# A state-space scan with one mix per four heads of both directions, skip terms as diagonals, and transposes three tiles behind the projections

## The chip, the cores and the metric

One program runs on all 8 cores of a Trainium2 chip, each core on its own tokens (cores 0 and 1: a sample of 1024 latent tokens and one context sequence of 256; cores 2 to 7: five context sequences of 256), 1280 tokens to a core. No core waits for another. The metric is the time of the slowest core in microseconds. A core has five instruction queues: PE (TensorE, matrix products), ACT (ScalarE), DVE (VectorE), POOL (GpSimd, which also issues the weight loads) and SP (which issues the other transfers). They are joined by semaphores alone; each runs its own list strictly in order.

## What is computed

Four layers, each with a token mixer and a squared-ReLU MLP. Layers 0 and 2 have the mixer that the change touches, layers 1 and 3 a Fourier mixer. Cut to what matters here:

```python
proj = h @ w_in                       # z, x/B/C, dt
xbc = silu(centred_dwconv(xbc, conv_w, conv_b, n_seg))      # 3 taps along the tokens
# per direction (backward: everything flipped), chunks of 128 tokens, 32 heads in 4 groups
cs = cumsum(dt * A)
decay = exp(where(mask, cs[l] - cs[s], -inf))
CB = einsum("bclgn,bcsgn->bclsg", Cc, Bc)
y_diag = einsum("bclsg,bclsgr,bcsgr,bcsgrp->bclgrp", CB, decay, dtc, xc)
states = einsum("bclgn,bclgr,bclgrp->bcgrpn", Bc, decay_to_end * dtc, xc)
h = h * chunk_decay + states          # from chunk to chunk
y_off = einsum("bclgn,bcgrpn,bclgr->bclgrp", Cc, h_starts, exp(cs))
y = y_f + y_b + d_skip[:, None] * xs
out = rmsnorm(y * silu(z), norm_w) @ w_out
```

The final states of both directions are outputs too.

## The kernel before

All activations lie with features on the partitions and the core's 1280 tokens along the free axis, as 10 chunks of 128. A layer's mixer runs in stages.

**Tables and z.** PE makes the gate projections z(0) to z(5), each 8 k-tiles of three products (512, 512 and 256 columns). ACT and DVE make tables of the cumulated exponents meanwhile, which `heads` on PE transposes in six batches (up to four products of 128 columns each) through one PSUM buffer, PM[0]; DVE casts each out (L1243).

**Projections and convolution.** For each of 24 tiles (per group four of x, one of B, one of C) PE projects into PA[t % 2]; ACT applies the middle tap and the bias (`conv_open`, L971), DVE adds the outer taps (`conv`, two instructions of 1279 columns and small corrections at sequence edges), ACT applies SiLU (`conv_close`, L984). `to_tm` on PE then transposes the tile to tokens on partitions, in three batches set between the k-tiles of the projection two tiles later; the sixth tile of a group is the product of B and C instead (CBT). ACT copies the first two batches from PM, DVE the third (`tm`). z(6) and z(7) come after the last projection.

**State phase.** For each chunk and direction, POOL weights x (`weigh`, L367), DVE multiplies the running state HB[d] in PSUM by the chunk's decay (`state_decay`), PE adds the chunk's product (`state_add`), and ACT copies the state out: `state_start` into a slot `hst` before each decay, `state_keep` into H[d] after every second chunk, which SP stores. Group 0 runs through all ten chunks here, beside z(8) to z(15), both directions in turn.

**Scan.** 40 steps y, four groups of ten chunks. A step has four quarters u, each one direction and four heads. `seg` on PE builds the exponents in PSUM (four products of 128 columns, two of 512), ACT takes exp (`decay`, L1063), DVE multiplies by CBT (`mix`, 128x512), PE multiplies by x (`y_within`, four products of 64 output rows). `y_open` adds the skip term from xD, which POOL computes for each step (L395); `y_before` and DVE's `scale_before` bring in the states, `y_close` adds them, and DVE's `gate` multiplies by silu(z). `weight` multiplies by the norm's weight in three parts a group, `gated_squares` sums squares. Beside group g, the states of group g + 1 run, chunk k in step k, both directions.

**Tail.** After the last gate ACT and PE make the inverse norm, PE broadcasts it in three products, and then the output projection starts.

The order on each engine is the order of the loops in the code; no scheduler changes it. All DVE products have line L1126 (`tt`), all products of PE L430 (`mm`), most copies of ACT L844.

## Time and profile before

| what | us |
|---|---|
| median of 3 runs | 3024.95 (3024.6 to 3226.36) |
| profiled execution | 3027.71, span of its slowest core (7) 3025.9 |
| the cores' spans | 3012.7 to 3025.9, mean granted clock 0.940 to 0.944 |
| PE busy | 2539.8 (84%) |
| DVE busy | 1174.6 (39%) |
| ACT busy | 1025.0 (34%) |
| POOL busy | 533.9 (18%) |

The chain of work that ended last is 70% PE, 10% ACT, 8% DVE, 4% DMA and 8% time in which no wait is seen. The mixer that is changed runs from about 106 to 775 us and from 1590 to 2216 us. A row of a timeline gives start, duration, engine, line, operation, tiles, shapes, count, and in brackets how long the engine had been idle and who ended that. Starts are those of the first instruction of the row.

### The profile page before, as it was taken

The page shows a single profiled execution, that of the slowest core. Times are in us where ns is not written, and L with a number is a line of the kernel's source. Part 1 is how long each engine was busy: PE and PEld are TensorE (multiplying, and loading weights), DVE is VectorE, ACT ScalarE, POOL GpSimd, SP SyncE. Part 2 cuts the span into 40 slices and gives each one's busy share as a digit, 9 for nine tenths or more (in the row PEclk, how much of TensorE's full clock was granted, in tenths as well). Part 3 has the DMA queues.
Part 4 walks back from the last instruction along what each step waited for, and adds up shares of the span by engine and source line. Part 5 has one row for each costly group of instructions (what it writes and reads, how often), then busy time and mean ns, then how long its engine had stood idle before and what let it go on. Part 6 is the DMA issues. An engine that isn't in the chain of part 4 may idle for free.

```text
span 3025.9 us, 45262 instructions; the slowest of 8 cores (3012.7 to 3025.9 us)
## 1 busy us (share of the span) xinstructions
PE 2539.8 (84%) x17006; PEld 1345.0 (44%) x17006; DVE 1174.6 (39%) x1624; ACT 1025.0 (34%) x1307; POOL 533.9 (18%) x542
## 2 busy tenths in 40 slices
PE   0588788887799969899977888888989996979996
PEld 0344444444355524355534444444435552435553
DVE  0366288842332131332123645887333212133202
ACT  0556455530421041522033655655142103142201
POOL 1001444301112100011200015442002210001110
PEclk9799899998799989899988998999989998989998
DMA  9234421107699940299952435111339994025562
GB/s 176 33 49 52 67 71 65 54 25 92 70 115 118 100 93 1 28 117 116 145 78 35 46 52 86 61 54 40 53 49 113 117 100 98 1 28 63 59 60 77
DMA packets 415664, 215.90 MB, mean 71 GB/s; under 512 B 189792, under 2 KB 395744, under 8 KB 415456
## 3 DMA queue, kind: packets, MB, share of 16 engines
q0 software_dynamic: 391840, 151.28, 45.7%
q1 hardware_dynamic: 23616, 61.74, 6.0%
q8 instruction: 144, 2.36, 0.3%
q14 instruction: 64, 0.52, 0.1%
HBM read 332.78 MB, written 31.46 MB: 120 GB/s over the span
## 4 chain that ended last, share of the span: by engine, by line
PE 70%; ACT 10%; issue 8%; DVE 8%; DMA 4%; DVEq 0%; ACTq 0%; POOL 0%; POOLq 0%; SPq 0%
PE pa L430 65%; PE pm L430 5%; DVE arena L1126 4%; DVE arena L1123 2%; DMA arena<-ada_w 2%; ACT arena L865 2%; ACT arena L854 2%; ACT arena L984 2%; ACT arena L1063 1%; DMA arena<-ssd_w_out 1%; DVE arena L1182 1%; ACT arena L844 1%; ACT arena L859 0%; ACT arena L857 0%; DVE arena L1337 0%
## 5 line engine op out<-in xcount | busy, mean ns | idle before, releaser
L430 PE MATMUL pa<-arena 128*128 128x512 bf16 (+3 forms) x14426 | 2385.7, 324 | 226.1 <-DVE arena L1126 93.0
L430 PEld LDWEIGHTS pa<-arena 128*128 128x128 bf16 (+1 forms) x14426 | 1230.6, 100 | 1320.8 <-issue 484.1
L1126 DVE TENSOR_TENSOR arena<-arena 128x512 bf16<-128x512 bf16 (+5 forms) x568 | 419.9, 748 | 533.6 <-ACT arena L888 391.3
L430 PE MATMUL pm<-arena 128*128 128x2 bf16 (+3 forms) x2580 | 239.3, 216 | 236.1 <-DMA arena<-ada_w 71.2
L1123 DVE SCALAR_TENSOR_TENSOR arena<-pa,arena 128x1279 f32<-128x1279 f32 (+2 forms) x160 | 202.4, 1282 | 593.6 <-PE pa L430 505.0
L854 ACT ACTIVATE arena<-arena 128x1280 bf16<-128x1280 f32 x72 | 86.9, 1262 | 803.0 <-PE pa L430 799.2
L888 ACT ACTIVATE arena<-pa 128x1280 f32<-128x1280 f32 x128 | 158.4, 1237 | 412.2 <-PE pa L430 412.2
L430 PEld LDWEIGHTS pm<-arena 128*128 128x128 bf16 x2580 | 130.7, 100 | 335.8 <-issue 299.6
L1063 ACT ACTIVATE arena<-pa 128x512 bf16<-128x512 f32 x320 | 190.8, 598 | 249.5 <-PE pa L430 239.1
L1126 DVE TENSOR_TENSOR arena<-pa,arena 128x512 bf16<-128x512 f32 (+2 forms) x304 | 196.0, 645 | 145.9 <-PE pa L430 145.3
L844 ACT ACTIVATE arena<-pm 128x512 bf16<-128x512 f32 (+2 forms) x370 | 210.1, 595 | 125.0 <-PE pm L430 124.8
L1123 DVE SCALAR_TENSOR_TENSOR arena<-arena 128x256 f32<-128x256 f32 (+3 forms) x210 | 173.9, 878 | 173.3 <-ACT arena L859 107.4
L343 POOL DMA_DIRECT2D arena<-mlp_w x128 | 129.6, 1013 | 565.1 <-PE pa L430 523.7
L343 POOL DMA_DIRECT2D arena<-ada_w x96 | 84.2, 880 | 820.4 <-PE pm L430 608.5
L367 POOL TENSOR_TENSOR arena<-arena 128x512 bf16<-128x512 bf16 x160 | 168.1, 1057 | 298.8 <-PE pm L430 283.5
L1126 DVE TENSOR_TENSOR pm<-pm,arena 128x512 f32<-128x512 f32 x160 | 110.0, 691 | 67.6 <-ACT arena L844 67.1
L343 POOL DMA_DIRECT2D arena<-ssd_w_in x50 | 43.7, 874 | 461.5 <-PE pa L430 381.1
L865 ACT ACTIVATE arena<-arena 128x1024 bf16<-128x1024 f32 (+1 forms) x128 | 99.0, 821 | 24.1 <-DVE arena L1123 22.7
L395 POOL TENSOR_TENSOR arena<-arena 128x512 bf16<-128x512 bf16 x80 | 84.1, 1051 | 117.0 <-PE pa L430 117.0
L971 ACT ACTIVATE arena<-pa,arena 128x1280 f32<-128x1280 f32 x48 | 68.1, 1418 | 58.1 <-PE pa L430 58.1
L984 ACT ACTIVATE arena<-arena 128x1280 bf16<-128x1280 f32 x48 | 60.5, 1261 | 5.6 <-DVE arena L1126 5.6
L945 ACT ACTIVATE arena<-pa 128x1280 bf16<-128x1280 f32 x32 | 39.1, 1235 | 66.5 <-PE pa L430 66.4
(36 smaller groups left out, 285.4 us busy)
## 6 DMA issues: line engine op xcount, KB each, us to landing
arena<-mlp_w POOLq DMA_DIRECT2D x128, 512.0 KB, 8.9
arena<-ada_w POOLq DMA_DIRECT2D x96, 512.0 KB, 7.9
st_out<-arena SPq DMA_DIRECT2D x80, 256.0 KB, 2.0
arena<-ssd_w_in POOLq DMA_DIRECT2D x32, 512.0 KB, 6.2
arena<-xT SPq DMA_DIRECT2D x16, 640.0 KB, 7.7
arena<-ssd_w_out POOLq DMA_DIRECT2D x16, 512.0 KB, 11.9
arena<-dftA SPq DMA_DIRECT2D x16, 512.0 KB, 6.8
x_spill<-arena SPq DMA_DIRECT2D x8, 640.0 KB, 7.8
```

What stands on the lines that cost most here:

```text
L343: pool.dma_start(out=dst, in_=src.rearrange("(k p) n -> p k n", p=128)).then_inc(S[w], tick(w, by=16))
L367: pool.tensor_tensor(out=h8(xwt[d][k % 2]), in0=h8(x_tm[g][:, c, :]), in1=perhead(wst, d, c, g), op=ALU.mult).then_inc(S["xw"], tick("xw", ...
L395: pool.tensor_tensor(out=h8(xD[y % 2]), in0=h8(x_tm[g][:, k, :]), in1=d_bc[:, g * 8:(g + 1) * 8].unsqueeze(2).to_broadcast([128, 8, 64]), ...
L430: return pe.matmul(out, lhsT, rhs, start=start, stop=stop, skip_group_check=True)
L844: return act.activation(out=out, in_=in_, func=AF.Copy)
L854: act.activation(out=sqb[k % 2], in_=src[:, k, :], func=AF.Square).then_inc(S["sq"], tick("sq", q, k))
L865: ins = act.activation(out=hT[:, k, r0:r1], in_=tmpf[k % 2][:, r0:r1], func=AF.Identity, bias=mb[:, b_off + k, u:u + 1])
L888: act.activation(out=rt[ft % 2], in_=PA[ft % 2][:, 0:T], func=AF.Relu).then_inc(S["rt"], tick("rt", i, ft))
L984: act.activation(out=out, in_=cvb[t % 2], func=AF.Silu).then_inc(S["cvs"], tick("cvs", j, t))
L1063: act.activation(out=LT[u % 2], in_=SEG[u % 2], func=AF.Exp).then_inc(S["lt"], tick("lt", j, u))
L1123: return dve.scalar_tensor_tensor(out=out, in0=in0, scalar=scalar, in1=in1, op0=op0, op1=op1)
L1126: return dve.tensor_tensor(out=out, in0=in0, in1=in1, op=op)
```

## The change

**Mixes.** LT and MT are 1024 wide: both directions of four heads. `decay` still takes exp of 512 columns at a time, and one `mix` of 1024 follows two of them. `y_within` makes, for each head, one product with diagD (the identity times the head's skip weight, made by POOL once a group) and one for each direction; `y_open` and xD go.

**States.** Direction 1 runs ten chunks ahead of the scan, direction 0 two, across the group borders. A chunk that starts a sequence (`fresh`) has no copy, decay, or product with the state; a loaded state is decayed straight from its SBUF copy (`loaded`). In a step PE places one state product after `y_before(y + 1, 0)` and one ahead of `y_close`.

**Stages before.** The table transposes are set between the k-tiles of z(5) and alternate two buffers. x tiles have three buffers, and a tile's transposes come three tiles behind its projection, after k-tiles 2, 4 and 7; those of tiles 21 and 22 between the k-tiles of z(6) and z(7).

**Tail.** The norm's weight is applied after the last gate, 16 instructions of 1280 columns, and the first output tile takes them k-tile by k-tile; the broadcasts of the inverse norm come after that tile.

In the diff, the old bodies of the loops over steps are left out, as they stand above.

```diff
-        xTt = [alloc("xTt%d" % q, T, BF16) for q in range(2)]
+        xTt = [alloc("xTt%d" % q, T, BF16) for q in range(3)]
+        hst = [place("hst%d" % q, R1 + q * 1024, 512, BF16) for q in range(13)]
-        Hin = [alloc("Hin%d" % d, 512, F32) for d in range(2)]
+        Hin = [alloc("Hin0", 512, F32), place("Hin1", R1 + 13 * 1024, 512, F32)]
-        LT = [alloc("LT%d" % q, 512, BF16) for q in range(2)]
-        MT = [alloc("MT%d" % q, 512, BF16) for q in range(4)]
+        LT = [alloc("LT%d" % q, 1024, BF16) for q in range(2)]
+        MT = [alloc("MT%d" % q, 1024, BF16) for q in range(2)]
-        xD = [alloc("xD%d" % q, 512, BF16) for q in range(2)]
+        diagD = [alloc("diagD%d" % q, 1024, BF16, "p (h l) -> p h l", h=8) for q in range(2)]
-        hst_at = [R1 + q * 1024 for q in range(20)] + [late + q * 1024 for q in range(4)]
-        hst = [place("hst%d" % q, o, 512, BF16) for q, o in enumerate(hst_at)]
...
+        def chunk_of(d, n):
+            return n % 10 if d == 0 else NCH - 1 - n % 10
+        def fresh(d, n):
+            return chunk_of(d, n) == (8, 9)[d]
+        def loaded(d, n):
+            return chunk_of(d, n) == (0, 7)[d]
+        def step_of(d, y):
+            return y if d == 0 else 10 * (y // 10) + 9 - y % 10
...
+                def weigh(d, n):
+                    g, c = n // 10, chunk_of(d, n)
+                    if n >= 2:
+                        pool.wait_ge(S["hb"], at("hb", j, d, n - 2))
+                    pool.tensor_tensor(out=h8(xwt[d][n % 2]), in0=h8(x_tm[g][:, c, :]), in1=perhead(wst, d, c, g),
+                                       op=ALU.mult).then_inc(S["xw"], tick("xw", j, d, n))
+                def skip_diagonal(g):
+                    if g >= 2:
+                        pool.wait_ge(S["Y"], at("Y", j, 10 * (g - 2) + 9))
+                    pool.tensor_tensor(out=diagD[g % 2], in0=ident.unsqueeze(1).to_broadcast([128, 8, 128]),
+                                       in1=d_bc[:, g * 8:(g + 1) * 8].unsqueeze(2).to_broadcast([128, 8, 128]),
+                                       op=ALU.mult).then_inc(S["dg"], tick("dg", j, g))
...
+                skip_diagonal(0)
                 for y in range(40):
+                    if y < 30:
+                        weigh(1, y + 10)
+                    if y < 38:
+                        weigh(0, y + 2)
+                    if y in (5, 15, 25):
+                        skip_diagonal(y // 10 + 1)
...
+                def heads(u):
+                    w, (c0, n4) = u // 3, QUADS[u % 3]
+                    if u >= 2:
+                        pe.wait_ge(S["hlT"], at("hlT", j, u - 2))
+                    else:
+                        pe.wait_ge(S["cumv"], at("cumv", j, u))
+                    if u in (0, 3):
+                        pe.wait_ge(S["tabv"], at("tabv", j, "hl%d" % w))
+                    for q in range(n4):
+                        ins = mm(PM[u % 2][:, q * 128:(q + 1) * 128], (cshl, nuhl)[w][:, c0 + q, :], ident, q == 0, True)
+                    ins.then_inc(S["hl_tr"], tick("hl_tr", j, u))
+                def heads_between(ki):
+                    if ki >= 2:
+                        heads(ki - 2)
-                z(5)
+                z(5, heads_between)
...
-                        if t >= 2 and ki in (3, 5, 6):
-                            to_tm(t - 2, (3, 5, 6).index(ki))
+                        if t >= 3:
+                            to_tm_between(t - 3, ki)
+                def to_tm_between(t, ki):
+                    if ki in (2, 4, 7):
+                        to_tm(t, (2, 4, 7).index(ki))
...
+                def state_add(d, n):
+                    pe.wait_ge(S["xw"], at("xw", j, d, n))
+                    if not fresh(d, n):
+                        pe.wait_ge(S["kc"], at("kc", j, d, n))
+                    elif n:
+                        pe.wait_ge(S["ho"], at("ho", j, d, n - 1))
+                    mm(HB[d], B_tm[n // 10][:, chunk_of(d, n), :], xwt[d][n % 2], fresh(d, n), False).then_inc(
+                        S["hb"], tick("hb", j, d, n))
+                z(6, lambda ki: to_tm_between(21, ki))
+                z(7, lambda ki: to_tm_between(22, ki))
                 to_tm(23)
-                state_open(0)
-                for k in range(NCH):
-                    if k < 8:
-                        z(8 + k)
-                    for d in (1, 0):
-                        state_add(0, k, d)
+                state_open()
+                for n in range(NCH):
+                    if n < 8:
+                        z(8 + n)
+                    state_add(1, n)
+                    if n >= 8:
+                        state_add(0, n - 8)
...
+                def y_within(v):
+                    y, hq = v // 2, v % 2
                     g, c = y // 10, y % 10
+                    if hq == 0:
+                        if y >= 2:
+                            pe.wait_ge(S["yg"], at("yg", j, y - 2))
+                        if c == 0:
+                            pe.wait_ge(S["dg"], at("dg", j, g))
+                        elif y == 1:
+                            pe.wait_ge(S["sz"], at("sz", j, 15))
+                    pe.wait_ge(S["mt"], at("mt", j, v))
                     for hh in range(4):
                         hl = hq * 4 + hh
                         p0 = (hl % 2) * 64
+                        out = YB[y % 2][p0:p0 + 64, (hl // 2) * 128:(hl // 2 + 1) * 128]
+                        xh = x_tm[g][:, c, hl * 64:(hl + 1) * 64]
+                        mm(out, xh, diagD[g % 2][:, hl, :], hl < 2, False)
+                        for d in range(2):
+                            ins = mm(out, xh, MT[v % 2][:, d * 512 + hh * 128:d * 512 + (hh + 1) * 128], False, False)
...
                 seg(1)
                 y_before(0, 1)
                 for y in range(40):
...
+                    seg(4 * y + 2)
+                    seg(4 * y + 3)
+                    y_within(2 * y)
+                    if y < 39:
+                        y_before(y + 1, 0)
+                    if y < 30:
+                        state_add(1, y + 10)
+                    if y < 39:
+                        seg(4 * y + 4)
+                        seg(4 * y + 5)
+                    y_within(2 * y + 1)
+                    if y >= 2:
+                        gated_squares(y - 2)
+                    if y < 39:
+                        y_before(y + 1, 1)
+                    if y < 38:
+                        state_add(0, y + 2)
+                    y_close(y)
                 gated_squares(39)
-                pe.wait_ge(S["gst"], at("gst", j))
-                for b, (r0, r1) in enumerate(RANGES):
-                    if b == 2:
-                        pe.wait_ge(S["gcp"], at("gcp", j, 0))
-                    mm(PM[b % 2][:, 0:r1 - r0], shin[32 * b:32 * b + 32, :], gr[32 * b:32 * b + 32, 0:r1 - r0],
-                       True, True).then_inc(S["gbc"], tick("gbc", j, b))
                 for ot in range(8):
                     if i == 0 and ot >= 5:
                         if ot == 5:
...
-                        pe.wait_ge(S["yn"], at("yn", j, 39))
+                    if ot == 1:
+                        pe.wait_ge(S["gln"], at("gln", j))
                     if ot >= 2:
                         pe.wait_ge(S["to"], at("to", j, ot - 2))
-                    linear(ot % 2, wv, 0, 16, 0, ygT, True, True).then_inc(S["wo"], tick("wo", j, ot))
+                    linear(ot % 2, wv, 0, 16, 0, ygT, True, True, ("yn", j) if ot == 0 else None).then_inc(
+                        S["wo"], tick("wo", j, ot))
                     release(n, "wo", j, ot)
+                    if ot == 0:
+                        pe.wait_ge(S["gst"], at("gst", j))
+                        for b, (r0, r1) in enumerate(RANGES):
+                            if b == 2:
+                                pe.wait_ge(S["gcp"], at("gcp", j, 0))
+                            mm(PM[b % 2][:, 0:r1 - r0], shin[32 * b:32 * b + 32, :], gr[32 * b:32 * b + 32, 0:r1 - r0],
+                               True, True).then_inc(S["gbc"], tick("gbc", j, b))
...
                 for y in range(40):
...
+                    decay(4 * y + 2)
+                    decay(4 * y + 3)
+                    if y <= 30:
+                        state_keep(1, y + 9)
+                    if y < 30:
+                        state_start(1, y + 10)
+                    if y < 39:
+                        decay(4 * y + 4)
+                        decay(4 * y + 5)
+                        state_keep(0, y + 1)
+                    if y < 38:
+                        state_start(0, y + 2)
+                    if y:
+                        gated_squares(y - 1)
...
+                def mix(v):
+                    g, c = v // 20, v // 2 % 10
+                    dve.wait_ge(S["lt"], at("lt", j, 2 * v + 1))
+                    if v >= 2:
+                        dve.wait_ge(S["ydone"], at("ydone", j, v - 2))
+                    tt(MT[v % 2].rearrange("p (h l) -> p h l", h=8), LT[v % 2].rearrange("p (h l) -> p h l", h=8),
+                       CBT[g][:, c, :].unsqueeze(1).to_broadcast([128, 8, 128]), ALU.mult).then_inc(
+                           S["mt"], tick("mt", j, v))
...
                 for y in range(40):
...
+                    mix(2 * y + 1)
+                    if y < 30:
+                        state_decay(1, y + 10)
+                    if y:
+                        gate(y - 1)
+                    if y < 39:
+                        scale_before(y + 1, 0)
+                        mix(2 * y + 2)
+                    if y < 38:
+                        state_decay(0, y + 2)
+                    if y < 39:
+                        scale_before(y + 1, 1)
                 gate(39)
-                weight(39)
+                dve.wait_ge(S["yg"], at("yg", j, 39))
+                for k in range(16):
+                    if k == 12:
+                        dve.wait_ge(S["sqg"], at("sqg", j, 39, 1))
+                    elif k == 0:
+                        dve.wait_ge(S["sqg"], at("sqg", j, 29, 1))
+                    dve.tensor_scalar(out=ygT[:, k, :], in0=ygT[:, k, :], scalar1=normw[:, k:k + 1],
+                                      scalar2=None, op0=ALU.mult).then_inc(S["yn"], tick("yn", j, k))
```

PE in the convolution stage, from one projection's start into its fourth k-tile. pm is the transposes' target, pa the projection's. Before:

```order
L430 MATMUL pa<-arena 128x512 [waits s_w3,s_cvv]
L430 MATMUL pa<-arena 128x512
L430 MATMUL pa<-arena 128x256
L430 MATMUL pa<-arena 128x512 x2
L430 MATMUL pa<-arena 128x256
L430 MATMUL pa<-arena 128x512 x2
L430 MATMUL pa<-arena 128x256
L430 MATMUL pa<-arena 128x512 x2
L430 MATMUL pa<-arena 128x256
L430 MATMUL pm<-arena 128x128 [waits s_cvs,s_tma]
L430 MATMUL pm<-arena 128x128 x3
```

Now:

```order
L457 MATMUL pa<-arena 128x512 [waits s_w4,s_cvv]
L457 MATMUL pa<-arena 128x512
L457 MATMUL pa<-arena 128x256
L457 MATMUL pa<-arena 128x512 x2
L457 MATMUL pa<-arena 128x256
L457 MATMUL pa<-arena 128x512 x2
L457 MATMUL pa<-arena 128x256
L457 MATMUL pm<-arena 128x128 [waits s_cvs,s_tma]
L457 MATMUL pm<-arena 128x128 x3
```

The first batch comes after three k-tiles instead of four, and belongs to the tile three back.

PE in a step of the scan. pm is the running state, 64x128 are the products of y_within, 128x128 and 128x512 of pa a seg, and the lone 128x512 is y_before. Before, from the second seg of a step to its first state product:

```order
L430 MATMUL pa<-arena 128x128 [waits s_lt]
L430 MATMUL pa<-arena 128x128 x3
L430 MATMUL pa<-arena 128x512 x2
L430 MATMUL pa<-arena 64x128 [waits s_mt]
L430 MATMUL pa<-arena 64x128 x3
L430 MATMUL pa<-arena 128x128 [waits s_lt]
L430 MATMUL pa<-arena 128x128 x3
L430 MATMUL pa<-arena 128x512 x2
L430 MATMUL pa<-arena 64x128 [waits s_mt]
L430 MATMUL pa<-arena 64x128 x3
L430 MATMUL pm<-arena 128x512 [waits s_xw,s_kc]
L430 MATMUL pa<-arena 128x512 [waits s_hbf,s_yo]
```

Now, from the first seg of a step:

```order
L457 MATMUL pa<-arena 128x128 [waits s_lt]
L457 MATMUL pa<-arena 128x128 x3
L457 MATMUL pa<-arena 128x512 x2
L457 MATMUL pa<-arena 128x128 [waits s_lt]
L457 MATMUL pa<-arena 128x128 x3
L457 MATMUL pa<-arena 128x512 x2
L457 MATMUL pa<-arena 64x128 [waits s_yg,s_mt]
L457 MATMUL pa<-arena 64x128 x11
L457 MATMUL pa<-arena 128x512 [waits s_hbf,s_yo]
L457 MATMUL pm<-arena 128x512 [waits s_xw,s_kc]
L457 MATMUL pa<-arena 128x128 [waits s_lt]
L457 MATMUL pa<-arena 128x128 x3
```

Before, the first state product of a step stood behind three seg; now it stands behind two, and the other two seg of the step follow it.

ACT in two steps of the scan. L1063 and L1082 are the exponents; copies that wait for s_hb and s_st_h are state_keep, the others state_start. Before:

```order
L1063 ACTIVATE arena<-pa 128x512 [waits s_seg,s_mt] x3
L844 ACTIVATE arena<-pm 128x512 [waits s_hb,s_st_h1]
L844 ACTIVATE arena<-pm 128x512 [waits s_hb,s_ob]
L1063 ACTIVATE arena<-pa 128x512 [waits s_seg,s_mt]
L844 ACTIVATE arena<-pm 128x512 [waits s_hb,s_st_h0]
L844 ACTIVATE arena<-pm 128x512 [waits s_hb,s_ob]
L1063 ACTIVATE arena<-pa 128x512 [waits s_seg,s_mt] x2
```

Now:

```order
L1082 ACTIVATE arena<-pa 128x512 [waits s_seg,s_mt] x2
L874 ACTIVATE arena<-pm 128x512 [waits s_hb,s_st_h1]
L874 ACTIVATE arena<-pm 128x512 [waits s_hb,s_ob]
L1082 ACTIVATE arena<-pa 128x512 [waits s_seg,s_mt] x2
L874 ACTIVATE arena<-pm 128x512 [waits s_hb,s_st_h0]
L874 ACTIVATE arena<-pm 128x512 [waits s_hb,s_ob]
```

Keep and start now follow pairs of exponents; before, each pair of copies followed a single one.

## Rows read from the trace of the kernel before

**Rows 1.** Busy time by stage (stretch, length, busy us of each engine, PEclk, DMA share, GB/s).

```profile
160.00:307.00 147.00, 125.73 (x826) 70.02 (x824) 93.87 (x144) 89.26 (x93) 13.98 (x16) 0.99 0.43 51
371.00:657.00 286.00, 237.85 (x2257) 130.76 (x2256) 221.16 (x381) 157.81 (x278) 99.08 (x95) 0.98 0.21 55
1852.35:2135.60 283.25, 236.55 (x2257) 130.39 (x2257) 219.98 (x380) 157.81 (x278) 99.07 (x95) 0.98 0.20 54
```

**Rows 2.** Waits of PE from 160 to 307 us (total, times, longest).

```profile
PE pm L430 <- ACT arena L984: 17.4, 21, 0.9
```

**Rows 3.** Timeline, two tiles of the convolution stage.

```profile
205.24 1.42 ACT L971 ACTIVATE arena<-pa,arena 128x1280 f32<-128x1280 f32 x1 [0.65 <-PE pa L430]
...
208.42 1.55 DVE L1123 SCALAR_TENSOR_TENSOR arena<-pa,arena 128x1279 f32<-128x1279 f32 x1
...
211.11 1.42 ACT L971 ACTIVATE arena<-pa,arena 128x1280 f32<-128x1280 f32 x1 [0.65 <-PE pa L430]
```

**Rows 4.** Chain of waits in group 3 of the scan (start, us, what).

```profile
643.68 1.04 PE pa L430 x7
...
644.86 0.61 ACT arena L1063
...
645.63 0.06 DVE arena L1126
...
645.97 0.69 DVE arena L1126
...
646.80 1.04 PE pa L430 x7
```

**Rows 5.** Timeline, table transposes and first projection.

```profile
152.26 0.39 PE L430 MATMUL pm<-arena 128*128 128x128 bf16 x4
...
158.95 7.33 PE L430 MATMUL pa<-arena 128*128 128x512 bf16 x28
```

**Rows 6.** Groups of DVE by shape (busy, mean ns, idle before).

```profile
L1126 DVE TENSOR_TENSOR pm<-pm,arena 128x512 f32<-128x512 f32 x160 | 110.0, 691 | 67.6 <-ACT arena L844 67.1 <-issue 0.3
...
L1126 DVE TENSOR_TENSOR arena<-pa,arena 128x1280 f32<-128x1280 f32 x16 | 23.9, 1491 | 143.6 <-PE pa L430 143.6
```

**Rows 7.** Chain of waits, eight k-tiles of z at full clock.

```profile
318.62 4.33 PE pa L430 x24
```

**Rows 8.** Timeline, last conv_open and the opening of the states.

```profile
299.15 1.42 ACT L971 ACTIVATE arena<-pa,arena 128x1280 f32<-128x1280 f32 x1 [0.65 <-PE pa L430]
...
318.03 0.59 PE L430 MATMUL pm<-arena 128*128 128x512 bf16 x2 [0.68 <-DVE arena L1281]
```

**Rows 9.** Timeline, group 1 of the scan: mixes, copies, POOL.

```profile
417.79 1.08 ACT L844 ACTIVATE arena<-pm 128x512 f32<-128x512 f32 x2
...
418.63 0.41 DVE L1126 TENSOR_TENSOR arena<-arena 128x512 bf16<-128x512 bf16 x1
...
424.64 1.04 POOL L367 TENSOR_TENSOR arena<-arena 128x512 bf16<-128x512 bf16 x1 [1.09 <-PE pm L430]
424.86 1.10 DVE L1126 TENSOR_TENSOR arena<-arena 128x512 bf16<-128x512 bf16 x1 [1.03 <-ACT arena L1063]
```

**Rows 10.** Timeline, end of the state phase: copy and decay.

```profile
361.39 0.60 ACT L844 ACTIVATE arena<-pm 128x512 bf16<-128x512 f32 x1 [0.38 <-PE pm L430]
...
362.09 0.70 DVE L1126 TENSOR_TENSOR pm<-pm,arena 128x512 f32<-128x512 f32 x1 [0.28 <-ACT arena L844]
```

**Rows 11.** Timeline, last gate, first broadcast, first output tile.

```profile
656.94 0.69 DVE L1126 TENSOR_TENSOR arena<-pa,arena 128x512 bf16<-128x512 f32 x1
...
661.22 2.08 PE L430 MATMUL pm<-arena 32*128 32x512 f32 x4 [1.56 <-ACT arena L1105]
...
665.21 1.03 PE L430 MATMUL pa<-arena 128*128 128x512 bf16 x2
```

**Rows 12.** Busy time in two stretches of the scan.

```profile
491.00:494.40 3.40, 1.21 (x13) 0.65 (x11) 3.40 (x7) 1.31 (x3) 1.00 (x1) 0.99 0.20 77
494.40:497.80 3.40, 3.40 (x21) 1.67 (x18) 2.32 (x5) 2.17 (x4) 0.83 (x1) 0.51 0.21 80
```

More of the change, by code:

```diff
@@ new lines, in store @@
+                def store(d, n):
+                    if n % 2:
+                        g, c, sto = n // 10, chunk_of(d, n), "st_h%d" % d
+                        sp.wait_ge(S["ho"], at("ho", j, d, n))
+                        sp.dma_start(out=st_d[c // 2, j, d][:, g * 512:(g + 1) * 512], in_=H[d]).then_inc(
+                            S[sto], tick(sto, j, n, by=16))
+                load(0, 0)
+                load(1, 0)
+                for n in range(9):
+                    store(1, n)
+                    if n == 3:
+                        load(1, 1)
@@ L296, in states @@
+                load(0, 1)
+                for y in range(40):
+                    if y <= 30:
+                        store(1, y + 9)
+                    if y < 39:
+                        store(0, y + 1)
+                    if y % 10 == 3 and y < 20:
+                        load(1, y // 10 + 2)
+                    if y % 10 == 9 and y < 20:
+                        load(0, y // 10 + 2)
+                    if y % 10 == 9:
+                        gy = y // 10
                         sp.wait_ge(S["Y"], at("Y", j, 10 * gy + 9))
@@ L1315, in scale_before @@
                 def scale_before(y, d):
+                    if (y, d) not in befores:
+                        return
                     g, c = y // 10, y % 10
```

394 lines of the change are left out of this document (131 added, 263 removed).

## The prediction

> **What bounds the kernel now.** I read the busy times by stage first, in the two layers that have a scan. From 160 to 307 us (projections and convolution) TensorE (PE) is busy 125.7 of 147 us; from 371 to 657 us (the scan) 237.9 of 286.0, in the second such layer 236.6 of 283.25 [rows 1]. MLP and Fourier layers aren't touched. Then the waits: in the convolution stage PE waits for ScalarE's SiLU (L984), 21 times for 17.4 us, 0.83 each [rows 2]. The timeline shows the period there: conv_open of one tile starts at 205.24, of the next at 211.11, 5.87 us [rows 3]. In the scan VectorE is busy 221.2 of 286 us. Its chain of waits gives the delays that I use for everything below [rows 4]: PE's start of y_before and seg to the exponent 1.18 us (0.22 for the product of 512 columns, 0.96 for seg), exponent to mix 0.77, mix to the next VectorE instruction 0.34, that one's start to the waiting PE 0.83. They add to 3.12 without a rest, and after them the same product comes again (646.80): the chain, not a busy engine, sets the half step of group 3. Groups 0 to 2 then take (284.6 - 10 x 6.24)/30 = 7.4 us a step.
>
> **The convolution stage.** (a) The six batches of table transposes stand alone between z(5) and the first projection: 152.26 to 158.95, 6.7 us [rows 5]. They move between the k-tiles of z(5) and cost their own 1.1 us there (four batches at 0.22, two at 0.11, by their columns); VectorE's casts of 0.69 [rows 6] end before PE asks for the buffer again, as two alternate. 5.6 us saved. The first 28 products after them took 7.33 us at the half clock [rows 5]; 24 take 4.33 at the full one [rows 7], so 28 take 5.05: another 2.3. (b) Three tiles back the SiLU is long done: 17.4 us of waits go. What is late next? Projection t+2 waits for VectorE's second tap of tile t, which ends 208.42 + 1.55 - 205.24 = 4.73 us behind conv_open's start [rows 3]; the next projection with its transposes takes 5.87 - 0.83 = 5.05, so PE stays the bound, with 0.2 us to spare after a hand-over of 0.14. VectorE's cast of the third batch falls into the 1.4 us of conv_open. (c) From the last conv_open at 299.15 to state_open at 318.03 are 18.9 us [rows 8]. Now tiles 21 and 22 ride inside z(6) and z(7). Laid out from that conv_open: z(6) ends at 5.0; its last batch waits for ScalarE (conv_close 23 ends 6.6, the copy 7.2) until 7.3; z(7) ends 12.3, sz(7) 13.5, tile 23's copies 14.1 and 14.6, VectorE's 15.05, state_open 15.2. 3.7 saved. Together 29.0 us a layer.
>
> **The state phase** under z(8) to z(15): each tile has one state product of 0.22 us instead of two: 8 x 0.22 = 1.7 saved. The copies and decays there stay covered by z's 4.33 us; without z each chunk would show its copy and decay, over 1.4 us.
>
> **The scan.** PE's work hardly changes: four seg a step stay (0.65 each, 1536 columns at 4.33 us for 10240 [rows 7]), 16 small products of y_within become 24, four of y_open go. The 160 mixes of 512 become 80 of 1024. A mix takes 0.41 us where POOL is silent [rows 9]; I take 0.67 for 1024, twice 0.41 less one fixed part of 0.16, which is what 0.69 us for 512 and 1.49 for 1280 fp32 elements leave over [rows 6]. The ends are 0.67 and 0.82. POOL's product of 1.04 us stretches a mix beside it to 1.10 [rows 9]; POOL loses 40 such products. In the Trainium skill (SBUF — State Buffer, section on the single rule) a VectorE product with both inputs in SBUF and a GpSimd instruction lock each other out; by that rule alone the scan would gain, and the two rows agree. In my schedule no mix meets one: POOL starts right behind a state product, when VectorE gates and scales from PSUM.
>
> What decides is where the state product went. Before, the decay and state_add of a step stood one to two seg behind the copy. Now PE's order is seg, seg, y_within, y_before, **state_add**, seg, seg; ScalarE copies the state behind both exponents, VectorE decays it behind the mix of both. So each half step is one serial loop: state_add 0.22, first seg 0.66, second seg to its exponent 0.96, to the mix 0.77, mix to decay 0.59 (0.67 less 0.08, as 0.34 follows a mix of 0.42), decay to PE 0.83: 4.03 us [rows 4]. In even steps the state is also kept: exponent, keep and start follow at 0.49 (two copies take 1.08 [rows 9]), then copy to decay 0.70 (361.39 to 362.09 [rows 10]) and 0.83: 0.22 + 0.66 + 0.96 + 0.49 + 0.49 + 0.70 + 0.83 = 4.35. PE has 2.5 us of work in it and stands 1.6 to 1.9. y_close adds 0.45 (1024 columns) to the second half: steps of 8.51 and 9.15.
> - Groups 0 to 2: 15 x (8.51 + 9.15) = 264.9. In six steps a fresh state needs only the keep (3.07 instead of 4.35): -7.7. In six the decay reads the loaded state: -1.9. 255.3.
> - Group 3 has only direction 0: the first half is PE's own 2.27 (two seg 1.31, y_within 0.74, y_before 0.22), then 0.66 + 0.96 + 0.77 + 0.59 + 0.83, and 0.67 for product and close: 6.75; with keep 7.07; fresh 5.8. 4 x 6.75 + 3 x 7.07 + 5.8 = 54.0. The last two steps have no state product: 5.1 and 4.3.
> - The first step still follows a long wait and starts slowly: 2.
>
> Sum 320.7 us against a mean of 284.6 [rows 1]: **+36.1 a layer**. The weighting by normw leaves the scan, but frees only VectorE, which now waits. skip_diagonal (some 2 us of POOL, four times) is covered by POOL's idle time; without it PE's first product of a group would wait that long.
>
> **The tail.** From gate(39) at 656.94 to the out projection at 665.21 are 8.3 us [rows 11]. Now PE may start when the squares are done, some 2.4 us behind gate(39), since each k-tile's weighting (about 0.5) is shorter than its three products (0.54). The broadcasts (661.22 to 665.21, 4.0 [rows 11]) come between output tiles 0 and 1: 8.3 - 2.4 - 4.0 = 1.9 saved.
>
> **Sum:** 2 x (36.1 - 29.0 - 1.7 - 1.9) = +7.0 on the profiled execution's 3027.7. The median of the runs stands 2.8 lower: **3032 us**.
>
> **Rivals.** *The loop does not bind* (faster). If decays came before PE asks, a step would be PE's own 4 x 0.66 + 2 x 0.74 + 4 x 0.22 + 0.45 = 5.4 us: 40 x 5.4 = 217, 68 less than now, and with the 33 saved elsewhere 2 x 101 less: 2825. It passes 2% faster from half steps of about 3.6 us. For it: VectorE's load falls most. Against it: the order on three engines, and that the same delays are the whole half step of group 3 now. Chance 0.15.
>
> *The clock falls in the scan* (slower). From 491.0 to 494.4 PE was busy 1.21 of 3.4 us behind one wait, and the next stretch ran at 0.51 [rows 12]. The new scan has stretches of 1.6 to 1.9 us without work, sixty and more a layer. At the half clock the seg and state_add of a half step add 1.3 us: 2 x 60 x 1.3 = 156 at most. PE would then hardly idle, and the clock should return, so at most half of it: 3110. It passes 2% slower (3085) from a third. Against it: my idles are shorter than that row's 2.2. The Trainium skill (TensorE: Matmul & The Clock Gate, section on the second failure mode) says that short, frequent idles between groups of products can make the clock swing to and fro; [rows 12] are a single fall. Chance 0.16.
>
> *The convolution gain is smaller*: VectorE's 0.2 us of slack is used up and tiles take 5.3, +5 a layer; a mix of 0.82 adds 5 more. It stays inside 2%.
>
> **Numbers.** Chances: forecast 0.69, faster rival 0.15, slower one 0.16. 2%, 60 us, is about what runs of this kernel can tell from no change. My own case runs 3005 to 3065 (0.1 us more in each loop is 6 a layer). The range takes in the near ends of both rivals: 2985 to 3095.
>
> **What would show it.** Conv_open's period 5.05 (right) or 5.87. The scan 321 us, with PE waiting for VectorE's decay some 50 times a layer, 1.6 to 1.9 us each. A granted clock in the scan of 0.95 or more; lower is the slower rival. A scan of 220 to 260 us is the faster one. The prediction falls if state products find their decay done, or if the idles halve the clock.

## The result and the profile after

The changed kernel takes 3057.1 us (four runs, 3051.5 to 3061.5), before 3024.8: a ratio of 1.0106, with a 95% interval of 1.007 to 1.0141. That is 1.1% slower, inside 2%, and inside my range of 2985 to 3095; but I had forecast 0.2%. Here and below a ratio leaves out runs in which one die ran at a lower clock than the other, and so do the medians.

The page of the changed kernel's slowest core (line 457 is what was line 430, 1145 was 1126, 1082 was 1063, 874 was 844, 1000 was 971):

```profile
span 3049.6 us, 44616 instructions; the slowest of 8 cores (3033.0 to 3049.6 us)
...
PE 2506.4 (82%) x17234; PEld 1351.8 (44%) x17234; DVE 1049.4 (34%) x1368; ACT 1007.9 (33%) x1275; POOL 464.5 (15%) x470
...
L457 PE MATMUL pm<-arena 128*128 128x2 bf16 (+3 forms) x2568 | 234.1, 212 | 368.6 <-DVE pm L1145 197.7
```

TensorE (PE) is busy 33 us less, VectorE 125 less, and the kernel is slower: it waits more. The last row says where. Before its products into PM (the state products among them) PE stood idle 197.7 us for VectorE's decay, in both layers.

The convolution stage, PE's waits (total, times, longest), and ScalarE's timeline of two tiles, to hold against [rows 2, 3]:

```profile
PE pm L457 <- ACT arena L874: 3.6, 2, 2.8
PE pm L457 <- DVE arena L1300: 1.1, 2, 0.7
PE pa L457 <- DVE arena L1142: 0.9, 2, 0.6
```

```profile
204.43 1.42 ACT L1000 ACTIVATE arena<-pa,arena 128x1280 f32<-128x1280 f32 x1 [1.36 <-PE pa L457]
...
209.03 1.42 ACT L1000 ACTIVATE arena<-pa,arena 128x1280 f32<-128x1280 f32 x1 [1.06 <-PE pa L457]
```

The 21 waits of 17.4 us are gone. The tiles' period, 5.87 in that pair of rows before, is 4.60 here and 4.97 on the mean (114.3 us over 23 periods; before 133.6, 5.81); I had said 5.05.

The scan (stretch, length, busy us of PE, PEld, DVE, ACT, POOL, then granted clock, DMA share, GB/s), first exponent to last in either layer, and PE's waits in the first, to hold against [rows 1]:

```profile
333.60:668.00 334.40, 231.22 (x2359) 135.05 (x2359) 160.08 (x250) 160.26 (x279) 76.40 (x71) 0.94 0.20 51
1822.90:2156.60 333.70, 229.32 (x2359) 134.16 (x2359) 160.05 (x250) 159.98 (x279) 76.38 (x71) 0.94 0.20 51
```

```profile
PE pm L457 <- DVE pm L1145: 94.3, 61, 2.1
PE pa L457 <- DVE arena L1145: 7.9, 7, 3.1
```

61 waits of 1.55 us for VectorE's decay: I had said some 50 of 1.6 to 1.9. The granted clock is 0.94, before 0.97 on this measure, and below the 0.95 that I had named as the bound to the slower rival. One half step in the timeline of all engines, without a kept state:

```profile
385.91 0.38 PE L457 MATMUL pm<-arena 128*128 128x512 bf16 x1 [1.04 <-DVE pm L1145]
...
387.09 1.25 ACT L1082 ACTIVATE arena<-pa 128x512 bf16<-128x512 f32 x2 [2.31 <-PE pa L457]
...
388.51 0.69 DVE L1145 TENSOR_TENSOR arena<-arena 128x1024 bf16<-128x1024 bf16 x1 [1.57 <-ACT arena L1082]
...
389.12 0.69 DVE L1145 TENSOR_TENSOR pm<-pm,arena 128x512 f32<-128x512 f32 x1
...
389.96 0.38 PE L457 MATMUL pm<-arena 128*128 128x512 bf16 x1 [0.62 <-DVE pm L1145]
...
392.74 1.08 ACT L874 ACTIVATE arena<-pm 128x512 f32<-128x512 f32 x2
...
394.84 0.46 PE L457 MATMUL pm<-arena 128*128 128x512 bf16 x1 [1.96 <-DVE pm L1145]
```

State product 385.91, exponents 387.09, mix 388.51, decay 389.12, state product again 389.96: 4.05 us, and 4.03 was forecast. The next half step has the two copies (392.74) and y_close in it: 4.88, forecast 4.80.

Sums by stage, as means of the eight cores and both layers of the profiled runs, per layer:

| stretch | before | after | change | forecast |
|---|---|---|---|---|
| first SiLU of z to first conv_open | 41.9 | 34.4 | -7.5 | -7.9 |
| first to last conv_open | 133.6 | 114.3 | -19.3 | -17.4 |
| last conv_open to first exponent | 67.8 | 63.5 | -4.3 | -5.4 |
| first to last exponent | 285.7 | 331.5 | +45.8 | +36.1 |
| last exponent to the MLP's first relu | 130.3 | 127.8 | -2.5 | -1.9 |

That is +12 a layer, +24 in all; forecast +7. The scan is where it differs.

### The profile page after: what moved, and what is told of

It is laid out like the page before. It is cut to its first block, busy times and chain, and to the rows that moved or that the text cites. A ratio compares the mean times of both kernels' runs of the same rounds, so it can differ in the third digit from the quotient of the medians.

```text
span 3049.6 us, 44616 instructions; the slowest of 8 cores (3033.0 to 3049.6 us)
## 1 busy us (share of the span) xinstructions
PE 2506.4 (82%) x17234; PEld 1351.8 (44%) x17234; DVE 1049.4 (34%) x1368; ACT 1007.9 (33%) x1275; POOL 464.5 (15%) x470
## 4 chain that ended last, share of the span: by engine, by line
PE 71%; ACT 12%; DVE 8%; issue 5%; DMA 4%; ACTq 0%; DVEq 0%; POOL 0%; POOLq 0%; SPq 0%
PE pa L457 66%; PE pm L457 5%; ACT arena L1082 3%; DVE pm L1145 3%; DVE arena L1142 3%; DMA arena<-ada_w 2%; ACT arena L874 2%; ACT arena L884 2%; ACT arena L895 2%; DVE arena L1145 1%; DMA arena<-ssd_w_out 1%; DVE arena L1201 1%; ACT arena L1097 0%; ACT arena L889 0%; ACT arena L887 0%
## 5 line engine op out<-in xcount | busy, mean ns | idle before, releaser
L1145 DVE TENSOR_TENSOR arena<-arena 128x1024 bf16<-128x1024 bf16 (+4 forms) x408 | 333.1, 829 | 746.9 <-ACT arena L918 390.1
L457 PE MATMUL pm<-arena 128*128 128x2 bf16 (+3 forms) x2568 | 234.1, 212 | 368.6 <-DVE pm L1145 197.7
L1082 ACT ACTIVATE arena<-pa 128x512 bf16<-128x512 f32 x320 | 190.2, 597 | 347.9 <-PE pa L457 338.9
L385 POOL TENSOR_TENSOR arena<-arena 128x512 bf16<-128x512 bf16 x160 | 167.4, 1050 | 562.7 <-PE pm L457 541.8
L874 ACT ACTIVATE arena<-pm 128x512 bf16<-128x512 f32 (+3 forms) x354 | 202.9, 592 | 80.3 <-PE pm L457 77.8
L1145 DVE TENSOR_TENSOR arena<-pa,arena 128x512 bf16<-128x512 f32 (+2 forms) x288 | 179.6, 643 | 131.7 <-PE pa L457 117.5
L1145 DVE TENSOR_TENSOR pm<-pm,arena 128x512 f32<-128x512 f32 x128 | 88.9, 695 | 75.9 <-ACT arena L874 75.4
L1204 DVE CAST arena<-pa 128x1280 bf16<-128x1280 f32 x8 | 11.9, 1491 | 110.2 <-PE pa L457 110.2
```

Of the source, the lines that this page charges most:

```text
L385: pool.tensor_tensor(out=h8(xwt[d][n % 2]), in0=h8(x_tm[g][:, c, :]), in1=perhead(wst, d, c, g), op=ALU.mult).then_inc(S["xw"], tick("xw", ...
L457: return pe.matmul(out, lhsT, rhs, start=start, stop=stop, skip_group_check=True)
L874: return act.activation(out=out, in_=in_, func=AF.Copy)
L1082: act.activation(out=LT[v % 2][:, d * 512:(d + 1) * 512], in_=SEG[d], func=AF.Exp).then_inc(S["lt"], tick("lt", j, u))
L1145: return dve.tensor_tensor(out=out, in0=in0, in1=in1, op=op)
```

## The experiments

My theory was the **loop**: state product, exponents, mix, decay and state product stand in series, and nothing else sets the half step. Its rivals: the **half clock** lengthens the scan, another **engine** binds it, or the convolution's gain is **given back**. Diffs are against the changed kernel unless it is said otherwise.

**1. The convolution part alone**, on the kernel before: tables inside z(5), three buffers, transposes three tiles back, nothing of the scan.

> Before's scan, with the table transposes between the matmuls of z(5), three xTt buffers and the transposes three tiles behind, and nothing else. In the changed kernel's trace these parts moved the first conv_open by -9.5 us (162.4 to 152.9), the 24 conv_opens by -19.0 and -19.6, and the stretch from the last conv_open to the first exponent by -3 to -6. Theory 'the stages add up': about -32 per layer, so 2955 to 2970 us, ratio about 0.979. Rival 'the gain is given back': the scan of before starts with less of its weighting done, or the weights of the next projections arrive late, and the total is above 2990.

Measured 2968.2 us, ratio 0.981 (0.9796 to 0.9825). The scan stayed at 286.2 and 284.2 us. So 58 us of gain are real, and the changed kernel is 89 above this one.

**2. The other parts alone:** the changed kernel with before's convolution stage; and before with only the tables moved into z(5).

> The changed kernel's scan, state phase and tail on before's convolution stage. Theory 'the parts add up': the changed kernel is 88.9 above e1_conv_alone, so this comes out 86 to 92 above before, 3111 to 3118; by my forecast's terms it would be 2 x (36.1 - 1.7 - 1.9) = 65, 3090. Rival 'the parts interact' (a later start of the scan changes its clock or weighting): more than 6 away from 3114.

> The kernel before with the table transposes between the matmuls of z(5) (alternating buffers), everything else as before. Theory 'the two parts of the stage add up': the first conv_open comes 9.4 us earlier per layer (162.4 to 153.0 in e1_conv_alone; my forecast for this part was 5.6 + 2.3 = 7.9), total 16 to 19 below before's 3025; the transposes' part of e1_conv_alone is then the rest, 39 to 42. Rival 'the half clock of the first projections is not saved but moved': only 5.6 a layer, 11 below before.

Measured 3117.1, ratio 1.03 (1.0279 to 1.032); PE waits there 17.4 us for the SiLU in 21 waits, as in [rows 2]. The parts add up: this one is +90 against the runs of before beside it, experiment 1 -58, together +32, as the changed kernel. The tables alone: 3015.0, ratio 0.9961 (0.9946 to 0.9977), 12 us. The number is the rival's, its reason is not: the first conv_open comes 7.4 us a layer earlier on the mean (41.9 to 34.5 behind the first SiLU), and on every core the time at half clock in that stretch fell from 17.1 to 10.2 us, so half clock was saved there; and of those 15 us 1.3 went again in the scans (287.5 and 285.2 us on the mean, 0.7 and 0.6 longer). My 9.4 was a bad reading: it compared start times, and those hold what came before the mixer too.

**3. TensorE's state product behind the next exponents' products.**

```diff
                     if y < 39:
                         y_before(y + 1, 0)
-                    if y < 30:
-                        state_add(1, y + 10)
                     if y < 39:
                         seg(4 * y + 4)
                         seg(4 * y + 5)
+                    if y < 30:
+                        state_add(1, y + 10)
...
```

(The product of direction 0 likewise, from the end of a step to behind the first two seg of the next.)

> The changed kernel with only TensorE's order altered: each state_add issued after the next two exponent matmul groups (seg) and not ahead of them. Theory 'loop': in the changed kernel each half step is state_add, seg, exp, mix, decay and again state_add, 4.05 to 4.88 us at full clock, with 128 waits of 3.2 us average at that matmul in the chain of waits. With seg issued ahead of it the loop is open, TensorE's own work of 5.4 to 5.9 us per step or the 6.5 us that the steps of group 3 take (measured: no backward state_add there) is next, and 30 steps per layer of 8.8 become 6.0 to 6.5: -70 to -85 per layer, total 2880 to 2920. Rival 'half clock or the other engines bound the step': total within 20 us of the changed kernel's 3057.

Measured 2863.3, ratio 0.9464 (0.945 to 0.9479). The scan, and PE's waits in it:

```profile
332.70:568.50 235.80, 210.83 (x2359) 123.62 (x2359) 179.06 (x250) 158.44 (x280) 78.93 (x71) 0.99 0.38 74
```

```profile
PE pm L457 <- DVE pm L1145: 12.8, 29, 0.6
PE pa L457 <- DVE arena L1145: 11.2, 21, 3.4
```

Same instructions, same counts (2359 products), 98.6 us less in this scan, and a total 17 us below the range that I expected. The loop was the bound, and the place of the state products in one engine's order made it.

VectorE is busy 179.1 us here and 160.1 in the changed kernel, with the same 250 instructions. The mixes are the difference: on core 0 in the first layer, 63 of the 79 mixes in the trace run beside a product of POOL and take 1.06 us on the mean; the others take 0.69. In the changed kernel 3 of 79 do. Where the state product goes also decides what POOL's weighting meets.

**4. Copies and decays ahead of exponents and mixes**, TensorE's order kept; first ScalarE's loop, then VectorE's (direction 0 likewise).

```diff
                 for y in range(40):
+                    if y <= 30:
+                        state_keep(1, y + 9)
+                    if y < 30:
+                        state_start(1, y + 10)
                     decay(4 * y + 2)
                     decay(4 * y + 3)
...
+                    if y < 30:
+                        state_decay(1, y + 10)
                     mix(2 * y + 1)
...
```

> The changed kernel with TensorE's order kept, and on ScalarE the copies of a state (state_keep, state_start) issued ahead of the two exponents of the half step, on VectorE state_decay ahead of the mix. Theory 'loop': what the copies and the decay wait for was done half a step or more before, so state_add finds its state decayed and no longer waits for the mix; the loop is open from its other side and the total comes out near e2_add_late, 2880 to 2930. Rival 'the mix and not the decay paces': the decay (0.8 us) now stands in front of the mix, the exponents behind the copies, and the total stays at 3040 or above.

Measured 2844.0, ratio 0.9399 (0.9383 to 0.9415): the scan takes 228.8 us. The loop opens from this side too, and the total is 36 us below the range that I expected. On core 0 in the first layer 36 of 79 mixes run beside a product of POOL and take 0.75 us, against experiment 3's 63 and 1.06. That this is why the scan is 8 us shorter than there was not tested.

```profile
332.40:561.20 228.80, 211.15 (x2359) 125.16 (x2359) 159.33 (x250) 159.10 (x279) 86.42 (x71) 0.99 0.31 75
```

**5. Only the kept states' copies ahead of the exponents**, `state_start` still behind them.

> The changed kernel with ScalarE's copies of kept states (state_keep) issued ahead of the two exponents, state_start still behind them, VectorE and TensorE as changed. Theory 'loop, with the path over two copies in every other step': half steps with a kept state (4.25 to 4.43 and 4.88 at full clock) fall to those without (4.05 and 4.50), since the mix path of 4.03 binds again; 0.2 to 0.4 in each of 30 a layer, -6 to -11 a layer at full clock, the total 3037 to 3047. Rival 'it opens the loop': as in e4_decay_early, below 2950. Rival 'the two copies do not matter': the same half steps and 3052 or more.

Measured 3018.8, ratio 0.9975 (0.9963 to 0.9987): 38 us below the changed kernel, more than the 10 to 20 that I expected. The timeline of TensorE, three half steps:

```profile
382.37 0.38 PE L457 MATMUL pm<-arena 128*128 128x512 bf16 x1 [1.11 <-DVE pm L1145]
...
386.87 0.38 PE L457 MATMUL pm<-arena 128*128 128x512 bf16 x1 [1.58 <-DVE pm L1145]
...
390.92 0.38 PE L457 MATMUL pm<-arena 128*128 128x512 bf16 x1 [0.62 <-DVE pm L1145]
...
395.42 0.38 PE L457 MATMUL pm<-arena 128*128 128x512 bf16 x1 [1.58 <-DVE pm L1145]
```

4.50, 4.05, 4.50: all are now half steps without a keep, as expected. Step by step two more things show. The half steps that lead to a fresh state's product, 3.07 and 3.29 us in the changed kernel at full clock, fell to 2.31 and 2.53: the keep behind both exponents had held them. And the time at half clock fell from 20 to 41 us a scan to 7 to 24. The scan lost 19.1 us on the mean (331.5 to 312.4): 9.6 in the steps of groups 0 to 2 at full clock, inside the 6 to 11 that I expected; about 5 by the clock; 3.4 in group 3 and 1.2 in the first step, which I had left out.

**6. Zeros in TensorE's idle time.** Matmuls of zeros ahead of each state product, added into the open bank.

```diff
+                def fill(y):
+                    for _ in range((6, 2)[y % 2]):
+                        mm(YB[y % 2], zeros_b, cb[:, 0:512], False, False)
...
+                    fill(y)
                     if y < 30:
                         state_add(1, y + 10)
```

> The changed kernel with matmuls of zeros (128x512, 0.22 us each, added into the open YB bank, so nothing changes in it) issued ahead of every state_add of the scan: 6 in steps of even number, where TensorE waits 1.96 us there, 2 in steps of odd number, where it waits 0.62 to 1.04. They lie in TensorE's idle time. Theory 'clock': the changed kernel's scan spends 25 to 41 us of each layer at half clock (before: 11 to 14), and these half steps are 7 to 12 us longer in all than the same ones at full clock; with the idle time filled the half clock goes (under 10 us per scan) and the total falls by 15 to 25, to 3032 to 3042. Rival 'the half clock costs nothing in a scan that waits on the loop': the granted clock rises and the total stays within 5 of 3057. Rival 'the filler delays the loop': both stay or the total rises by up to 0.2 per half step, +30.

> e3_fill with the matmuls of zeros in groups 0 to 2 only. In e3_fill group 3 took 71.9 us against the changed kernel's 64.7, since TensorE waits for no state product in half of its half steps and the zeros were added to its own work there; groups 0 to 2 took 261.5 at full clock against 263 to 270 in the changed kernel, by core. Theory 'half clock costs about 5 us a layer on the mean core and up to 8 on the slowest': group 3 goes back to 64.7, the total falls from e3_fill's 3055.8 by 14, to 3038 to 3045, 12 to 19 below the changed kernel's 3057. Rival 'half clock costs nothing': groups 0 to 2 give back elsewhere and the total stays at 3052 to 3060.

With zeros everywhere: 3055.8, ratio 1.0103 (1.0086 to 1.0119), no change in the total. With zeros in groups 0 to 2: 3043.9, ratio 1.0082 (1.0055 to 1.0109), too near the changed kernel's interval to decide by itself. The traces do decide. Scan of the second kind, its slowest core:

```profile
336.20:662.50 326.30, 267.85 (x2599) 146.51 (x2599) 160.14 (x250) 160.49 (x280) 76.46 (x71) 0.99 0.20 53
```

The clock is 0.99 and the scan takes 324.7 to 326.3 us on all cores and in both layers, 326.0 on the mean. In the changed kernel it took 326.7 (the core with the least time at half clock) to 334.4 (the one with the most), 331.5 on the mean. In the first kind, groups 0 to 2 were as short (261.6), but my zeros stood on the path in group 3 (71.9 us instead of 64.7) and hid it. So the zeros gain 5.5 us a layer.

That is less than the half clock costs, since the zeros cost something themselves. One group of the changed kernel ran at full clock throughout (core 5); below it the one with the most half clock (core 6, first layer), and the first one's counterpart with zeros:

```profile
1906.80:1992.50 85.70, 55.24 (x605) 32.55 (x603) 42.16 (x66) 42.44 (x74) 22.70 (x22) 1.00 0.15 53
```

```profile
422.30:514.80 92.50, 63.54 (x605) 36.79 (x603) 42.24 (x66) 42.42 (x74) 22.70 (x22) 0.89 0.15 50
```

```profile
1909.40:1996.20 86.80, 72.39 (x684) 38.89 (x682) 42.19 (x66) 42.41 (x75) 22.69 (x22) 1.00 0.16 53
```

85.7 us without zeros, 86.8 with them. The half steps that lead to a fresh state's product show why; first the changed kernel's, then the one with zeros:

```profile
485.43 0.38 PE L457 MATMUL pm<-arena 128*128 128x512 bf16 x1 [1.96 <-DVE pm L1145]
...
488.50 0.38 PE L457 MATMUL pm<-arena 128*128 128x512 bf16 x1 [0.60 <-ACT arena L874]
```

```profile
484.55 0.38 PE L457 MATMUL pm<-arena 128*128 128x512 bf16 x1 [0.67 <-DVE pm L1151]
...
488.15 0.38 PE L457 MATMUL pm<-arena 128*128 128x512 bf16 x1
```

3.07 us became 3.60 (and 3.29 became 3.83 in the other direction): six products of zeros are more than the 0.60 us of idle time there, and no wait is left. The usual half steps have the same length in both. Summed over the 29 steps behind the first, from instances at full clock, groups 0 to 2 take 248.6 us without zeros and 251.7 with them, and the changed kernel took 257.4. So the half clock costs it 8.8 us a layer; the zeros take that away and cost 3.1.

**7. The mix split in two**, the first under the second exponent; and the same with the zeros.

```diff
+                    for d in range(2):
+                        dve.wait_ge(S["lt"], at("lt", j, 2 * v + d))
...
+                        ins = tt(MT[v % 2][:, hd].rearrange("p (h l) -> p h l", h=4), LT[v % 2][:, hd].rearrange("p (h l) -> p h l", h=4),
+                                 CBT[g][:, c, :].unsqueeze(1).to_broadcast([128, 4, 128]), ALU.mult)
+                    ins.then_inc(S["mt"], tick("mt", j, v))
```

> The changed kernel with each mix of 1024 issued as two of 512, the first as soon as its own exponent is done (so under the second exponent), both into the same MT buffer, one signal behind the second. Theory 'loop': of the half step only the second mix of 0.41 us remains in place of 0.67 to 0.69, so 0.26 less in each of some 60 half steps a layer: -31 in all, 3022 to 3032. It also tests the size of the mix in my sum (0.59 from mix to decay). Rival 'the fixed part of one more instruction and its semaphore eat the gain': 3045 to 3060.

> e7_mix_split with the matmuls of zeros of e6_fill_30 in groups 0 to 2. In e7_mix_split the half steps without a kept state fell by 0.18 us at full clock (4.50 to 4.32, 4.05 to 3.87), those with one stayed, and the half clock rose to 20 to 54 us a scan. Theory 'the half clock took the gain': with it filled, the scan falls from e6_fill_30's 326.2 to 317 to 320, total 3026 to 3032. Rival 'the split gains no more than 11 in all whatever the clock': the scan stays at 323 or more and the total at 3038 or more.

Split alone: 3043.4, ratio 1.0067 (1.0054 to 1.008). With zeros: 3027.9, ratio 1.0017 (0.9991 to 1.0044). The slowest cores' scans:

```profile
331.90:663.20 331.30, 222.32 (x2319) 136.38 (x2359) 178.64 (x329) 160.26 (x279) 76.37 (x71) 0.92 0.20 51
```

```profile
336.40:657.60 321.20, 269.39 (x2599) 147.23 (x2599) 178.51 (x329) 160.07 (x279) 76.38 (x71) 0.98 0.21 53
```

The split took 0.18 us from half steps without a keep (4.05 to 3.87, 4.50 to 4.32) and nothing from those with one, whose path goes over the copies and not over the mix. I had counted 0.26 in all of them, and 3043 is neither theory's number. Part of the gain went again: the scans spent 20 to 55 us at half clock, and their mean is 326.8 us. With zeros in the gaps seven of eight cores take 318.6 to 319.2 us, all of them in the second layer, 7 below experiment 6. So what the zeros gain grew from 5.5 to 7.6 us a layer, and by the sum over steps of experiment 6 the half clock's cost grew from 8.8 to 11.0. This is its clearest case here: one edit with it and without, granted clocks of 0.92 and 0.98, and disjoint intervals.

**8. Both orders together, and both with the split mix.**

> The orders of e2_add_late and e4_decay_early together: copies and decays ahead of the exponents and mixes, and TensorE's state_add behind the next two seg. In e4_decay_early TensorE is busy 201 of 215 us of groups 0 to 2 and waits 6.6 us for a decay and 6.8 us for a mix (21 times each). Theory 'TensorE is the bound now': the waits for the decay go, 6 to 10 us a layer, total 2825 to 2838 against e4_decay_early's 2844.8. Rival 'the waits only move to the mix': total 2842 to 2850.

> e5_both with the mixes split as in e7_mix_split. Theory 'TensorE is the bound': what is left of its waits for a mix (6.8 us in 215 in e4_decay_early) shrinks by 0.26 each, 3 to 6 us a layer, total 5 to 12 below e5_both. Rival 'VectorE becomes the bound': 80 more instructions a layer with their fixed part of 0.15 delay the decays, and the total is that of e5_both or up to 10 above.

Measured 2837.0, ratio 0.9385 (0.9367 to 0.9402), and 2824.8, ratio 0.9339 (0.9325 to 0.9353). The scan of the first, and PE's waits in it:

```profile
336.60:554.70 218.10, 205.96 (x2359) 123.61 (x2359) 169.04 (x250) 158.94 (x278) 79.31 (x71) 0.99 0.32 78
```

```profile
PE pa L457 <- DVE arena L1146: 11.0, 23, 3.3
PE pa L457 <- ACT arena L1082: 0.8, 3, 0.4
```

No wait for a decay is left, and PE is busy 206 of 218 us: 5.45 us a step, its own work. The scans are 10 us a layer shorter than experiment 4's (228.0 to 218.1 on the mean), at the upper end of what I expected, and the mean over the cores fell by 13.5 in all: some 3 us are given back behind the two scans (from the last exponent to the MLP 147.0 instead of 146.4 and 112.1 instead of 109.8) and 2 ahead of them. The total fell by only 7. In two of the three executions behind it two cores ran at granted clocks of 0.939 to 0.943 and took 2827.6 to 2838.9 us, where the other cores took at most 2825.3.

The second kernel has the same scan (218.6) and a total 12 us lower, 0.5%. The mean over the cores is only 4 us lower; the rest is those slower cores of the first kernel. It is the fastest kernel here, 200 us under the kernel before.

## Why the prediction was right and where it was wrong

- **Convolution stage, state phase and tail: right.** Forecast -29.0, -1.7 and -1.9 a layer, measured -31.1 together for the first two and -2.5. Experiment 1 gives the first 29 by itself (29.2 by the same sums), and the state phase is the 1.7 us by which the stretch ahead of the first exponent is shorter in the changed kernel than there (65.2 to 63.5). The tiles gained 2 us more than the forecast's 17.4, the end of the stage 1 less.
- **The loop: right in its mechanism and its half step** (4.05 to 4.88 measured, 4.03 to 4.80 forecast), and shown by experiments 3 and 4, which open it on different engines, and by experiment 5, which shortens its path over the copies.
- **The step that failed is the scan's sum, +36.1 a layer: it is +45.8.** The scan takes 331.5 us instead of 320.7, and the one before, from exponent to exponent, 285.7 instead of my 284.6. Of the 10.8 us:
  - 8.8 are the half clock (experiments 6 and 7). I had it as a rival case with a chance, all or half of 156 us, and put nothing of it into the forecast's own sum. My reason against it was that the new idle times are shorter than the 2.2 us of [rows 12]; with waits of 0.6 to 2.1 us the clock fell all the same. It came in part: 0 to 20 us of a group's 88 at half clock, in different groups on different cores.
  - 3.0 are 15 pairs of steps at 17.86 in place of 17.66, 0.05 us in each half step. Against them stand the 2 that I had added for the first step, which aren't needed. The discount for fresh and loaded states, 9.6, was right: groups 0 to 2 took 266.9 us, 258.1 without the half clock, and 15 pairs at 17.86 are 267.9. The half step to a fresh state was forecast at 3.07 and took 3.07.
  - 1.2 are group 3 (64.6 instead of 63.4).
- **The slowest core.** The mean over cores rose by 26 us (3018 to 3044), the slowest core by 30 to 32. The half clock falls on other cores each time, and the kernel's time is that of the unluckiest. A sum for one core doesn't hold this.
- **The mix.** 0.69 us for 1024, forecast 0.67. It is in the path of only half of the half steps of groups 0 to 2, as experiment 7 shows: those with a keep didn't get shorter.
- **The faster rival was told with the right number.** It said 2825 us if the loop did not bind. With both orders changed it doesn't: the scan takes 218.1 us on the mean, and the rival's sum had 217; the total is 2837.0. That 2824.8 was then measured too is luck, since that kernel also splits the mixes. The changed kernel's order just doesn't open the loop.
- **The slower rival's mechanism is there, at some 18 us of its 156.** The Trainium skill (TensorE: Matmul & The Clock Gate, section on the second failure mode) tells of a kernel that cycles through PSUM buffers, in which short, frequent idle times between groups of products make the clock swing between its two levels, and throughput is lost with it. The granted clock of 0.92 to 0.94 beside 0.98 to 0.99 with zeros agrees. Here it cost 8.8 to 11.0 us of a scan of 332 or 327.

## What to carry to other kernels

When work is moved in one engine's order, write down the chain through all engines that leads back to it, with a delay from a row for each link, and ask which link doesn't need to stand there. Here a product and its decay could have been ready half a step before; asked for in the wrong place they cost some 95 us a layer, and moving the two calls of `state_add` on one engine gave it back. Busy shares fell on PE, VectorE, ScalarE and POOL while the time rose, so a lower share says nothing by itself.

## What the runs showed of the hardware

Matmuls of zeros held the granted clock at 0.99 where TensorE otherwise stood idle 0.6 to 2.0 us in each half step of 4 to 5 us and was granted 0.94. They are free only where the idle time is longer than they are: at a fresh state six of them made the half step 0.53 us longer.

In the changed kernel a group of ten steps took 85.7 us with no half clock, 87.5 to 88.7 with 6.8 us of it, and 92.5 with 20.5 us.

Whether shorter half steps bring more half clock or less isn't settled. With the mix split, 0.18 us less in half of the half steps, it rose from 20 to 41 us a scan to 20 to 55; with the kept states' copies moved, which shortened the other half steps, it fell to 7 to 24.

A mix of 1024 columns on VectorE took 0.69 us, and 1.06 on the mean when a product of POOL ran at the same time (experiment 3).
